# A hybrid attention block: the rotated queries and the values stay in SBUF across the second barrier

## What was changed

Two tiles move from the third block to what is kept from the second on: `aq`, now with both blocks of queries, and `vals`. The rotation writes each block of queries to its own half of `aq`; the store to DRAM, the loads in the third block and the waits on both are gone. `qz` gets a tile of its own. The values are loaded in the second block, in the first place of the round behind the one that loads `qz`, and the second block's transfer queue ends with a wait for them. VectorE's wait for two small constants in the third block moves from its start to the first normalisation.

```diff
-            if what == "aq":
-                self.put("sp", low + at("m0"), "aq_out", i)
         self.put("sp", b, "own", 0)
+        self.put("sp", b + STAGES, "vals", 0)
...
-        aq = sb("aq", [P, 2, A_HEADS, P], f32r)
+        aq, vals = kept["aq"], kept["vals"]
+        qz = sb("qz", [P, NO, 2, H, P])
...
-        qz = aq[:, :, :, :].rearrange("p u h s -> p (u h s)").bitcast(fp32).rearrange("p (o k h s) -> p o k h s", o=NO, k=2, h=H)
...
             if what == "aq":
-                return aq[:, 0], aq[:, 1], aq[:, 0], unit(i, 0)
+                return aq[:, n, 0], aq[:, n, 1], aq[:, n, 0], unit(i, 0)
...
-                    if kind == "aq_out":
-                        sp.wait_ge(lowered, i + 1)
-                        sp.dma_start(aqT[side.units[i][1]], aq[:, :, :, :].rearrange("p a h s -> p (a h s)").bitcast(fp32)).then_inc(aq_out, 16)
+                    if kind == "vals":
+                        sp.dma_start(vals[:, :, :, :].rearrange("p c g d -> p (c g d)").bitcast(fp32), valsT.rearrange("p n x -> p (n x)")).then_inc(vals_in, 16)
                         continue
                     if kind == "own":
-                        sp.wait_ge(aq_out, 16 * NO)
...
             run_rounds(steps, extra)
-            sp.wait_ge(aq_out, 16 * NO)
+            sp.wait_ge(vals_in, 16)
...
                         act.wait_ge(rotated, n + 1)
-                        if side.units[n][0] == "aq" and side.aq_before(n):
-                            act.wait_ge(aq_out, 16 * side.aq_before(n))
                         nc.scalar.activation(hi_lo(n)[0], unit(n, 0), ACT.Copy).then_inc(rounded, 1)
...
-def attention_and_mlp(nc, S, OWN, a, valsT, aqT, kept, outT):
+def attention_and_mlp(nc, S, OWN, a, kept, outT):
...
-        vals = sb("vals", [P, NT, KV_HEADS, 2 * HD], f32r)
-        aq = sb("aq", [P, NO, 2, A_HEADS, P], f32r)
+        vals, aq = kept["vals"], kept["aq"]
...
-            queries = lambda o: sp.dma_start(aq[:, o].rearrange("p a h s -> p (a h s)").bitcast(fp32), aqT[o]).then_inc(q_in[o], 16)
-            queries(0)
-            sp.dma_start(vals[:, :, :, :].rearrange("p c g d -> p (c g d)").bitcast(fp32), valsT.rearrange("p n x -> p (n x)")).then_inc(v_in, 16)
-            for o in range(1, NO):
-                queries(o)
...
-                pe.wait_ge(q_in[u // PAIRS], 16)
...
-                pe.wait_ge(v_in, 16)
...
-            dve.wait_ge(const_in, 32)
             for s in SLOTS:
...
                 if k == 0:
+                    dve.wait_ge(const_in, 32)
                     dve.wait_ge(rstd_done, 1)
...
                 "ones": sb("ones", [P, P]), "eps_col": sb("eps", [P, 1]),
+                "aq": sb("aq", [P, OWN // P, 2, A_HEADS, P], f32r), "vals": sb("vals", [P, S // P, KV_HEADS, 2 * HD], f32r)}
```

More of the change, by code:

```diff
@@ L916, in __init__ @@
             self.put("dve", free[i], what, o)
-    def aq_before(self, i):
-        return len([u for u in self.units[:i] if u[0] == "aq"])
     def span(self, unit):
@@ L958, in deltanet_and_selection @@
     side = SidePlan(S, OWN)
-    n_dram, dinv_dram, y_dram, gates_dram, valsT, aqT = blocks
+    n_dram, dinv_dram, y_dram, gates_dram, valsT = blocks
     keys, bias, mix, ident, ones, eps_col = [kept[n] for n in "keys bias mix ident ones eps_col".split()]
@@ L1008, in deltanet_and_selection @@
         by_cos, by_sin, rotated, rounded, lowered = map(sem, "by_cos by_sin rotated rounded lowered".split())
-        aq_out, begun, probed, selected, sel_s, trial_set = map(sem, "aq_out begun probed selected sel_s trial_set".split())
+        vals_in, begun, probed, selected, sel_s, trial_set = map(sem, "vals_in begun probed selected sel_s trial_set".split())
         block = ctx.enter_context(nc.Block())
@@ L1629, in attention_and_mlp @@
         ss_bank = lambda second: ps[:, 4 + second, 0:OWN]
-        const_in, x_in, v_in, stored = map(sem, "const_in x_in v_in stored".split())
-        q_in = [sem(f"q_in{o}") for o in range(NO)]
+        const_in, x_in, stored = map(sem, "const_in x_in stored".split())
         w_in = [sem(f"w_in{k}") for k in range(RAW)]
@@ L2049, in program @@
                 "bias": sb("bias", [P, OWN // P, S], bf16), "mix": sb("mix", [P, KC, OWN]),
-                "ones": sb("ones", [P, P]), "eps_col": sb("eps", [P, 1])}
+                "ones": sb("ones", [P, P]), "eps_col": sb("eps", [P, 1]),
+                "aq": sb("aq", [P, OWN // P, 2, A_HEADS, P], f32r), "vals": sb("vals", [P, S // P, KV_HEADS, 2 * HD], f32r)}
         kept |= early
         deltanet_and_selection(nc, S, OWN, topk, projT, a, blocks, kept)
-        attention_and_mlp(nc, S, OWN, a, *blocks[4:], kept, outT)
+        attention_and_mlp(nc, S, OWN, a, kept, outT)
 def shape_constants(S, OWN, core):
@@ L2138 @@
     blocks += [internal("gates_dram", (S // P, B_HEADS * P))]
-    blocks += [internal("valsT", (P, 4, S // 4 // P * KV_HEADS * 2 * HD)), internal("aqT", (OWN // P, P, 2 * A_HEADS * P))]
+    blocks += [internal("valsT", (P, 4, S // 4 // P * KV_HEADS * 2 * HD))]
     outT = nc.dram_tensor(_OUT, (KC, P, OWN), fp32, kind="ExternalOutput").ap()
```

## The computation

```python
qa = rope(qa.reshape(bsz, seq, A_HEADS, A_HEAD_DIM), pos)      # 8 heads of 64
ka = rope(ka.reshape(bsz, seq, A_KV_HEADS, A_HEAD_DIM), pos)   # 2 key/value heads
va = va.reshape(bsz, seq, A_KV_HEADS, A_HEAD_DIM)
...
_, sel = lax.top_k(iscore, topk)                               # 256 keys of each query
...
s = jnp.einsum('bqngd,bqknd->bqngk', qg, k_sel).astype(jnp.float32) * (A_HEAD_DIM ** -0.5)
p = jax.nn.softmax(s, axis=-1).astype(v.dtype)
o = jnp.einsum('bqngk,bqknd->bqngd', p, v_sel)
```

## The kernel as it stood

| | us |
|---|---|
| time, median of 3 runs | 1119.86 (1111.49 to 1126.98) |
| the profiled execution's own time | 1118.75 |
| its span, slowest core (core 1) | 1117.0 |
| spans of the 8 cores | 1104.0 to 1117.0 |
| TensorE busy | 940.7 (84%) |
| VectorE busy | 698.6 (63%) |
| ScalarE busy | 650.3 (58%) |
| GpSimd busy | 471.3 (42%) |

### Its profile

One profiled execution on the slowest core, in us unless ns is written; L12 is line 12 of the kernel. 1 busy time (PEld: TensorE's weight loads), 2 busy tenths in 40 slices (PEclk: granted clock), 3 DMA queues, 4 the chain that ended last, 5 costly groups with the idle time before them and its releaser, 6 DMA issues. The chain is left out here.

```text
span 1117.0 us, 17061 instructions; the slowest of 8 cores (1104.0 to 1117.0 us)
## 1 busy us (share of the span) xinstructions
PE 940.7 (84%) x5905; PEld 813.7 (73%) x5905; DVE 698.6 (63%) x1222; ACT 650.3 (58%) x1202; POOL 471.3 (42%) x645
## 2 busy tenths in 40 slices
PE   4989899999999846567677877866888889999996
PEld 3767678888888725566577766754666789999996
DVE  4667556657555476969977766426887445555543
ACT  5445347767666466768888545434666445454442
POOL 2320438476544336657563778500000124334430
PEclk9989989999999956989998999997999989999999
DMA  6726655564444436867533332205100245555651
GB/s 199 230 86 187 213 178 153 182 212 131 149 127 137 137 69 131 201 169 167 128 84 91 91 85 69 50 4 210 36 1 1 77 132 180 180 171 189 190 188 38
DMA packets 121445, 146.71 MB, mean 131 GB/s; under 512 B 32560, under 2 KB 86416, under 8 KB 120592
## 3 DMA queue, kind: packets, MB, share of 16 engines
q1 hardware_dynamic: 115024, 135.66, 42.8%
q10 hardware_dynamic: 6336, 9.96, 2.5%
HBM read 123.02 MB, written 22.58 MB: 130 GB/s over the span
## 5 line engine op out<-in xcount | busy, mean ns | idle before, releaser
L288 POOL TENSOR_TENSOR wl<-e_front,wh 128x1024 fp32r<-128x1024 f32 x53 | 129.5, 2444 | 204.4 <-ACT wh L608 204.2
L774 PE MATMUL ps<-xh,wh 128*128 128x512 f32 (+1 forms) x480 | 181.9, 379 | 17.6 <-DVE xl L303 11.9
L1662 POOL TENSOR_TENSOR m_wl<-m_raw,m_wh 128x1024 fp32r<-128x1024 f32 x38 | 91.2, 2399 | 249.8 <-ACT m_wh L1819 249.8
L775 PE MATMUL ps<-xl,wh 128*128 128x512 f32 (+1 forms) x480 | 177.7, 370 | 0.0
L776 PE MATMUL ps<-xh,wl 128*128 128x512 f32 (+1 forms) x480 | 177.6, 370 | 0.0
L774 PEld LDWEIGHTS ps<-xh,wh 128*128 128x128 f32 x480 | 93.3, 194 | 39.5 <-issue 16.7
L479 DVE SCALAR_TENSOR_TENSOR conv_out<-ps,cw,conv_out 128x511 f32<-128x511 f32 (+3 forms) x108 | 77.5, 718 | 69.0 <-ACT conv_out L628 66.4
L776 PEld LDWEIGHTS ps<-xh,wl 128*128 128x128 f32 x480 | 93.2, 194 | 15.2
L775 PEld LDWEIGHTS ps<-xl,wh 128*128 128x128 f32 x480 | 93.6, 195 | 14.6 <-issue 0.5
L1759 PE MATMUL m_ps<-m_ah,m_wh 128*128 128x256 f32 x320 | 94.6, 296 | 3.4 <-DVE m_al L1998 2.5
L1819 ACT ACTIVATE m_wh<-m_raw 128x1024 fp32r<-128x1024 f32 x72 | 75.7, 1051 | 34.6 <-DMA m_raw<-w_units 34.6
(11 more groups left out here) (263 smaller groups left out, 2390.9 us busy)
## 6 DMA issues: line engine op xcount, KB each, us to landing
m_raw<-w_units SPq DMA_DIRECT2D x72, 512.0 KB, 4.1
e_front<-w_proj SPq DMA_DIRECT2D x54, 512.0 KB, 4.4
x_raw<-xT SPq DMA_DIRECT2D x32, 512.0 KB, 6.5
projT<-conv_out ACTq DMA_DIRECT2D x32, 256.0 KB, 3.8
e_front<-projT SPq DMA_DIRECT2D x32, 256.0 KB, 5.6
e_front<-gates_dram SPq DMA_DIRECT2D x16, 256.0 KB, 5.3
n_dram<-g_N SPq DMA_DIRECT2D x16, 256.0 KB, 2.4
g_Dinv<-dinv_dram SPq DMA_DIRECT2D x16, 256.0 KB, 3.1
```

Source lines behind the costliest of these rows:

```text
L288: engine.tensor_tensor(wl[:, n % WR], w_raw[:, n % RAW], wh[:, n % WR].bitcast(fp32), ALU.subtract).then_inc(done, 1)
L774: nc.tensor.matmul(acc, high[:, k, :], part(xh), start=(k == 0), stop=False)
L775: nc.tensor.matmul(acc, high[:, k, :], part(xl), start=False, stop=False)
L1662: engine.tensor_tensor(wl[:, n % RING, :], raw[:, n % RAW, :], wh[:, n % RING, :].bitcast(fp32), ALU.subtract).then_inc(done, 1)
```

## Measured

The edit saved 0.79% of the run time.

The changed kernel takes 1113.24 us (median of 20 runs, 1105.16 to 1172.32) beside 1118.59 us for the kernel before in as many. The ratio is 0.9921 with a 95% interval of 0.9894 to 0.9948: 8.8 us faster, between 5.8 and 11.9. A second set of runs, taken with the last experiments, gave 0.9968 (0.9934 to 1.0001), 3.6 us. One die of the chip is often granted a lower TensorE clock than the other, and the slowest core then measures that, so the ratio leaves out the clearly slowed runs and is not the quotient of the two medians. Beside it I give the mean span of the cores of undisturbed dies, those on which all four cores had a granted clock of at least 0.94. This mean is 1105.6 and 1105.9 us for the kernel before (20 and 37 dies, in the runs beside the experiments) and 1098.5 and 1099.2 us for the changed kernel (29 and 14 dies, in its two sets of runs): about 7 us less.

The account below looks back on a forecast made before the run. The prediction took the bound to be a start, not a rate: TensorE waiting for the queries' load at the second barrier. Its terms, 8.1 + 0.5 - 0.5 = 8.1 us, led from 1119.9 to about 1112 us, range 1103 to 1121.

Parts of the forecast that it names:

- the start of the third block is set by the queries' load: Second barrier: TensorE idles 11.22 us for the rotated queries' load; without it, scores start at about 753.1, saving 8.1 us.
- the shift reaches the end whole: Attention and dense part after the barrier do the same work in the same order, so the 8.1 us reach the end.
- ScalarE's table load fits beside the first scores: Start of the third block: ScalarE's table load of 1.28 us was claimed to fit beside TensorE's first scores.
- the stores' removal gives 0.5 us by way of a wait of ScalarE: Second stage: ScalarE's 1.3 us wait for the first store of the queries goes; half a microsecond was counted.
- the early load of the values costs 0.5 us: Second stage: 2 MB of values load inside one round; small transfers queued behind may come late, put down as 0.5 us.
- as forecast, it ended inside its round: Second stage: the values' early load should end inside its round, judged from 13.7 us landing and 21.7 us between query roundings.
- The strongest way to the other side: Second stage: recurrence's round waits 13.7 us for small transfers, losing 5.6 us, about 1125 us; slower by over 2%: chance 0.03.
- The two small terms: Second stage: 0.5 us gained from ScalarE's store wait and 0.5 us lost to small transfers behind the early values.
- The sum of 8.1 us: Whole kernel: forecast gain of 8.1 + 0.5 - 0.5 = 8.1 us, from 1119.9 to about 1112 us.
- the large term: Second barrier: 8.1 us saved by removing the queries' load that TensorE waits for before its first scores.

## Afterwards

### Why the prediction came out as it did

The main cause is the load of the rotated queries at the second barrier. Before, TensorE's first score came 7.16 us behind the barrier in the mean of the cores, and now it comes 0.04 us behind it; the part from the barrier to the end went from 361.8 to 355.0 us. With that load and its wait put back into the changed kernel, beside the stores that feed it, the ratio to the kernel before was 1.0003; with the stores alone put back it was 0.9943 and 0.996. The measured gain is 8.8 us (5.8 to 11.9) in the first comparison and 3.6 (0 to 7.4) in the second; both intervals hold the 7 us that the marks inside the profile give, and that the mean span of the cores gives too (1105.8 to 1098.8 us, over the dies on which all four cores had a granted clock of at least 0.94).

Point by point:

- That the start of the third block is set by the queries' load, and that taking it away saves 8.1 us: the mechanism was right. The size was read from the slowest core. There it is 8.1 us (8.12 to 0.03), but on four of the eight cores the first score came only 5.9 to 6.2 us behind the barrier, and the mean is 7.1. The load landed after 7.1 to 7.6 us on cores 1, 2, 5 and 7 and after 5.0 to 5.3 us on the others. The term was a microsecond too high.
- That the shift reaches the end whole: right. From the first score to the end it is 354.6 us before and 354.9 after.
- That ScalarE's table load fits beside the first scores: right. It runs from 757.00 to 758.28, and the first exponential, which needs the mask of four pieces first, starts at 761.62.
- That the stores' removal gives 0.5 us by way of a wait of ScalarE: too small, and for an incomplete reason. With the stores put back the wait is there again, 0.7 and 1.2 us in the mean of the cores in two executions, but the round that issues the first store is longer by 2.3 us, and 1.2 us (+- 0.6) of that reaches the end, by the same mean span. In this round GpSimd also waits longer for the blocks that it solves (4.1 to 6.0 us with the stores, 3.0 to 3.5 without); what lengthens the round beyond ScalarE's wait was not isolated.
- That the early load of the values costs 0.5 us because small transfers queued behind it come late: the step that failed, in its size and in its path. With the load alone moved back behind the barrier the mean span fell by 1.7 us (+- 0.7) in the runs beside the changed kernel, and by 1.0 (+- 0.5) over all runs of the two. In the profiles the round that has the load takes 19.3 to 19.8 us in the mean of the cores in five executions, and 18.4 to 19.1 in three without the load. Behind the values nothing was issued for 10.6 us or more; what came late in these five executions was issued ahead of them, and it came late only where the neighbouring core was loading its values.

Where that time goes can be read from TensorE's rows in this round. Before (core 1), the first matmul behind the loads of the solved diagonal blocks, g_Dinv and its transpose g_Y, hardly waited:

```profile
558.85 1.16 PE L1208 MATMUL g_ps<-g_Dinv,g_LT 128*128 128x128 f32 x8 [0.25 <-DMA g_Y<-y_dram]
```

In the changed kernel, on the same core, it waited 2.72 us, and the round is longer by 2.9 (21.6 us instead of 18.7):

```profile
561.39 1.17 PE L1202 MATMUL g_ps<-g_Dinv,g_LT 128*128 128x128 f32 x8 [2.72 <-DMA g_Y<-y_dram]
```

The transfer queue of the changed kernel in this round:

```profile
555.14 0.50 SPq L1097 DMA_DIRECT2D g_Y<-y_dram  x1
555.75 0.44 SPq L934 DMA_DIRECT2D e_front<-gates_dram  x1
556.24 0.97 SPq L937 DMA_DIRECT2D e_front<-projT  x2
557.25 2.48 SPq L1102 DMA_DIRECT2D k_vals<-valsT  x1
572.45 0.36 SPq L1079 DMA_DIRECT2D n_dram<-g_N  x1
```

The loads of g_Y in this round and the next one take, from issue to landing:

```profile
DMA to landing us min/median/max: 3.4/4.8/6.2
```

The load of g_Y was issued 2.1 us ahead of the values, and it still lands 6.2 us after its issue, at 561.3, where the longer of the two before took 3.8. But this order of the queue is the same on every core, and most cores lose nothing. The slow core's neighbour, core 0, had issued its own load of the values 1.4 us ahead of this load of g_Y, if both cores are taken to start together:

```profile
553.70 0.62 SPq L1102 DMA_DIRECT2D k_vals<-valsT  x1
```

In all five executions with the early load (40 cores) the time since that issue on the other core of the pair (0/1, 2/3, 4/5, 6/7) separates the slow loads of g_Y from the others:

| g_Y issued, against the neighbour's load of the values | cores | g_Y lands after, us |
|---|---|---|
| ahead of it, or 8.1 us and more behind it | 26 | 3.1 to 3.6 |
| 1.4 to 6.1 us behind it | 11 | 5.5 to 7.2 |
| 7.1 to 8.0 us behind it | 3 | 4.0 to 4.3 |

In the three executions with no such load in this round g_Y lands after 3.1 to 3.8 us, but for two cores of 24 with 5.1, which stay unexplained. Eight of these 24 issue it at the second row's distance behind the place where the neighbour's values would have stood, and seven of the eight land after 3.1 to 3.7 us; so it is not the neighbour's other transfers. A core's own values, 2.1 us behind in its queue, do not slow its load of g_Y, and those of its neighbour, by these times, do. No run moved the load on one core alone, and what the two cores share there is not shown. The Trainium skill (DMA: Bandwidth & Descriptors, section "Two DMAs through the same engine are not ordered") says that the descriptors of a queue start in order but are pipelined; the trace agrees in so far as the transfer issued first was not slowed by the larger one behind it on those 26 cores. The transfer of the values landed 14.8 us after its issue, at 572.1, before the round's next store was issued at 572.45: as forecast, it ended inside its round.

The strongest way to the other side, that the recurrence waits for its small transfers for all the 13.7 us that the values' load may take, did not come: most of the load lies beside work, and 0.8 us of the round are lost in the mean of the cores.

The two small terms had been put down as cancelling; measured, they are 1.2 us for the stores and 1.0 to 1.7 us against it for the values, and they cancel too. The sum of 8.1 us was near the measured 7 because the large term was known from a row; that the two small ones were too small alike is luck. So is part of the nearness of 1112 us to the measured 1113.24: the sum was taken from 1119.9 us, the median of 3 runs, where that of 20 is 1118.59. The range of 1103 to 1121 us holds the time of the unchanged kernel too, so the time alone says little for the mechanism; the wait at the barrier, with and without the load, does.

### What to carry to other kernels

An idle engine behind a barrier, with a transfer as its releaser, is worth what the row says, and it reaches the end if the block behind it starts with that engine; but read the wait on every core, as it went from 5.9 to 8.5 us here. Data that the block before has made and that is needed at once should stay in SBUF; data that is needed later can be loaded behind the barrier: the values had 5.4 us or more to spare there, and moved early they only disturbed a round that waits on small transfers. When a large transfer is moved into another stage, look at the small ones that the neighbouring core has in flight at that time too, and not only at those queued behind it.

### What had not been expected of the hardware

The shorter idle time gave nothing back in the clock. In the kernel before TensorE had been idle for 11.22 us when the scores began, after the change only 3.14 us, behind 8 us in which the granted clock was 1.00. Both begin the scores at the lower level. Core 1 of the kernel before (columns: us, busy us of PE, PEld, DVE, ACT, POOL, then granted clock, DMA share, GB/s), in the first 3.3 us of scores and the stretch after it:

```profile
761.20:764.50 3.30, 3.30 (x8) 2.72 (x9) 1.77 (x5) 0.00 (x0) 0.00 (x0) 0.50 1.00 427
764.50:770.00 5.50, 4.94 (x18) 2.81 (x18) 5.36 (x21) 3.42 (x3) 0.00 (x0) 0.95 0.97 404
```

The same of the changed kernel, with the 8 us ahead of the barrier:

```profile
757.00:760.30 3.30, 3.27 (x8) 2.72 (x9) 1.73 (x5) 1.28 (x1) 0.00 (x0) 0.50 0.46 107
760.30:766.00 5.70, 5.09 (x19) 2.68 (x18) 5.56 (x21) 3.61 (x3) 0.00 (x0) 0.99 0.54 216
749.00:757.00 8.00, 3.15 (x18) 2.16 (x18) 0.75 (x1) 2.05 (x5) 1.26 (x1) 1.00 0.00 0
```

A granted 0.50 is the 1.2 GHz level. In both kernels the first 3.3 us of scores run at it, and then VectorE, busy for 5.36 of 5.50 and 5.56 of 5.70 us, sets the pace.

The queries' first 1 MB landed after 4.8 to 5.3 us on all eight cores when their stores and loads were put back and the values stayed early, so that they were not loaded beside them. The Trainium skill (SBUF — State Buffer, section "The DMA setup-cost knee") fits a transfer as 2 us and its bytes at 436 GB/s; by that page the estimate for 1 MB is 4.4 us, a little below what the runs show. In the kernel before, where 2 MB of values and a second megabyte of queries follow, the four cores with 7.1 to 7.6 us are in each of the pairs 0/1, 2/3, 4/5 and 6/7 the one that reached the barrier later, 1.5 to 9.8 us behind its neighbour. These are the pairs that separate the slow loads of g_Y. That they share memory with a neighbour that is loading at that time is only argued here; their own transfers behind it can't be the whole reason, since the other four cores have the same ones and landed after 5.0 to 5.3 us.
